# Start of an eight-core encoder trunk: positions loaded ahead of x, validity behind the modulation units, and the two modulation units of a block finished one after the other between pieces of the products

## The chip, the cores and the metric

One Trainium2 chip. The same program runs on eight cores, each with its own 128 tokens of the sequence and a halo before them; the cores don't talk to each other. The metric is the device time of the slowest core in microseconds (us), lower is better. One execution was taken by the hardware profiler.

## The reference

Two layers, both with RMSNorm and a modulation (shift, scale, gate) computed from a vector `c`. The start of the kernel, with which this case deals, computes:

```
c_act = silu(c)
mod = c_act @ ada_w[i] + ada_b[i]                 # 1024 x 6144 per layer
sh1, sc1, g1, sh2, sc2, g2 = split(mod, 6)
h = rmsnorm(x, norm1_w[i]) * (1.0 + sc1) + sh1
proj = h @ w_in                                   # layer 0: q, k, v of attention
cos, sin = rope_cos_sin(positions)                # rotate q and k
scores = where(valid, q @ k, -inf)                # keys of the window that exist
```

Then come attention with sinks, its output projection, a gated convolutional FFN, and a second layer with a gated linear recurrence in place of attention.

## The kernel before

**Layout.** Activations lie with the model dimension on partitions: `x` is 128 x 8 x 320 (`KT` = 8 slices of the 1024 features, `WIN` = 320 tokens with the halo). A product with split weights takes three matmuls for each slice (`w_hi*in_hi`, `w_hi*in_lo`, `w_lo*in_hi`). ScalarE makes the high half of each weight tile (L378), VectorE the low half (L383), GpSimd that of every fourth tile (tile 3 is the first of them).

**The start.** SyncE issues all loads from one queue. `start_sync` gives their order: `vec` (all the small vectors), two halves of `x`, the identity, modulation units 0 and 1, positions, validity, weight tiles 0 to 2, modulation units 2 to 7. A unit is 1 MB of the modulation matrix in one of four buffers (`ADA_RING` = 4); so the load of unit u waits until TensorE has used unit u - 4.

The first norm's shift and scale are made in four blocks b of 256 features (`ADA_UNITS` = 4, `BLOCK_K` = 2 slices): unit 2b is the shift, unit 2b+1 the scale of that block. A unit goes through four steps:

- `block_pe` on TensorE (L565): 16 matmuls of the unit with silu(c), into a PSUM bank;
- `block_copy` on VectorE (L574): that bank to SBUF;
- `block_sum` on TensorE (L579): two transposing sums over the copied rows;
- `block_finish` on VectorE (L588, and for the scale L593, `gain`): the bias is added, the gain is formed.

With both done, `dve_apply` scales the block's two slices (L710), ScalarE adds the shift and rounds to the high half (`in_hi`, L680), VectorE makes the low half (L692), and TensorE can run that block's share of the first three products K, V and Q (tiles 0, 1, 2; `front_products`, L927: 6 matmuls for each tile, 18 for each block). In TensorE's program the products of block b-1 stand behind `block_pe` of unit 2b. Each engine runs its own program in order, and semaphores tie them.

VectorE's program starts with `angle()` and `sine()` (L866 to L874), which wait for the positions (`s_pos`), reduce the rotary angles and leave the arguments of the sine and cosine for ScalarE (L842, L843). Then four instructions make `bias`, the mask to be added to the scores, from `valid` (L884). Only then do the block steps come. Behind the blocks stand a sign for `sin` (L897) and the rotation of k (L1087 to L1090).

Of the kernel before, what the change touches and what calls it, by code (L numbers as in the profile page):

```python
# [201 lines left out]
def trunk(nc, window, x_blocks, pos_blocks, valid_blocks, vec_in, ada_in, w_in, ident_in, masks_in, out, rings):  # L202
# [11 lines left out]
    with ctx:  # L214
# [556 lines left out]
        def window_program(x_src, pos_src, valid_src, first):  # L771
# [18 lines left out]
            def start_sync(sp):  # L790
                if first:
                    setup.sync(sp)
                    half = KT // 2 * WIN
                    for i in range(2):
                        sp.dma_start(x[:].rearrange("p k n -> p (k n)")[:, i * half:(i + 1) * half],
                                     x_src[:, i * half:(i + 1) * half]).then_inc(s_x[i], 16)
                    setup.sync_ident(sp)
                    ada.load(sp, 0)
                    ada.load(sp, 1)
                    sp.dma_start(pos_i[:], pos_src).then_inc(s_pos, 16)  # L800
                    sp.dma_start(valid[:], valid_src).then_inc(s_valid, 16)
                else:
                    row = slice((RING_BLOCKS - 2) * BLOCK - CHUNK, RING_BLOCKS * BLOCK)
                    sp.dma_start(pos_i[:], pos_src.rearrange("b n -> (b n)")[row].partition_broadcast(P))\
                        .then_inc(s_pos, 16)
                    sp.dma_start(valid[:], valid_src.rearrange("b n -> (b n)")[row].partition_broadcast(P))\
                        .then_inc(s_valid, 16)
                    before, halo, own = (x_src[RING_BLOCKS - 3 + b].rearrange("p (k n) -> p k n", k=KT)
                                         for b in range(3))
                    sp.dma_start(x[:, :, 0:HALO], before[:, :, BLOCK - CHUNK:]).then_inc(s_x[0], 16)  # L810
                    sp.dma_start(x[:, :, HALO:OWN], halo).then_inc(s_x[0], 16)
                    sp.dma_start(x[:, :, OWN:], own).then_inc(s_x[0], 16)
                if first:
                    for n in range(FRONT_TILES):
                        ws.load(sp, n)
                    for u in range(2, FIRST_UNITS):
                        ada.load(sp, u)

            def stream_sync(sp):

# [29 lines left out]
            def start_dve(dve, st):  # L850
                magic = 1.5 * 2.0 ** 23
                parts = two_pi_parts()
                pi32 = 3.1415925

                def reduce_angle(dst, src, unit, shift):

                    st.link(dve.tensor_scalar(turns[:], src, 1.0 / (2 * np.pi * unit), shift, ALU.mult, ALU.add))
                    st.link(dve.tensor_scalar(turns[:], turns[:], magic, None, ALU.add))
                    st.link(dve.tensor_scalar(turns[:], turns[:], magic, None, ALU.subtract))
                    for c in parts:  # L860
                        st.link(dve.scalar_tensor_tensor(dst, turns[:], -c * unit, src, ALU.mult, ALU.add))
                        src = dst

                def angle():
                    dve.wait_ge(s_pos, 16)
                    st.link(dve.tensor_copy(ang[:], pos_i[:]))  # L866
                    st.link(dve.tensor_scalar(ang[:], ang[:], vec[:, C_FREQ:C_FREQ + 1], None, ALU.mult))
                    reduce_angle(ang[:], ang[:], 4096.0, 0.0)

                def sine():  # L870
                    reduce_angle(sin[:], ang[:], 1.0, 0.0)
                    st.link(dve.tensor_scalar(sin[:], sin[:], pi32, -pi32, ALU.min, ALU.max))

                    dve.scalar_tensor_tensor(cos[:], sin[:], -1.0, sin[:], ALU.mult, ALU.max).then_inc(s_ang, 1)  # L874

                if first:
                    setup.vector(dve)
                angle()
                sine()
                if first:  # L880
                    setup.vector_ready(dve)
                dve.wait_ge(s_valid, 16)
                for c in range(Q_CHUNKS):
                    dve.tensor_scalar(bias[:, c], valid[:, CHUNK * c:CHUNK * c + KEYS], 1e30, -1e30,  # L884
                                      ALU.mult, ALU.add).then_inc(s_bias_ready, 1)
                for b in range(ADA_UNITS):
                    if first:
                        ada.block_copy(dve, 2 * b)
                        ada.block_copy(dve, 2 * b + 1)
                        ada.block_finish(dve, 2 * b)  # L890
                        ada.block_finish(dve, 2 * b + 1)
                    n_attn.dve_apply(dve, st, block_ks(b))
                    if b == 0:
                        ws.lo_to(dve, FRONT_TILES - 1)
                ws.lo_to(dve, AHEAD - 1)
                dve.wait_ge(s_rope, 1)
                st.link(dve.tensor_scalar(sin[:], sin[:], vec[:, C_SIGN:C_SIGN + 1], None, ALU.mult))  # L897

            def start_pe(pe):
                if first:  # L900
                    setup.tensor(pe)
                for k in range(KT):
                    n_attn.pe_total(pe, k)
                for b in range(ADA_UNITS):
                    if first:
                        ada.block_pe(pe, 2 * b)
                    if b > 0:
                        front_products(pe, b - 1)
                    if first:
                        ada.block_pe(pe, 2 * b + 1)  # L910
                        ada.block_sum(pe, 2 * b)
                        ada.block_sum(pe, 2 * b + 1)
                front_products(pe, ADA_UNITS - 1)

            def front_products(pe, b):

                for n in range(FRONT_TILES):
                    s = n % W_RING
                    lo, w = (0, WIN) if n < T_Q else (Q0, QW)
                    cut = slice(lo, lo + w)  # L920
                    if b == 0:
                        ws.wait(pe, n)
                    for k in block_ks(b):
                        if n == 0:
                            pe.wait_ge(n_attn.in_ready, k + 1)
                        for j, (a, h) in enumerate(((w_hi, in_hi), (w_hi, in_lo), (w_lo, in_hi))):
                            ins = pe.matmul(bank(n)[:, 0:w], a[s][:, k], h[:, k, cut], start=(k == 0 and j == 0),  # L927
                                            stop=(k == KT - 1 and j == 2), skip_group_check=True)
                    if b == ADA_UNITS - 1:
                        ins.then_inc(ws.done, 1)  # L930
# [1111 lines left out]
```

## Time and profile before

| | us |
|---|---|
| median of 3 runs | 672.94 |
| lowest and highest run | 654.41, 697.45 |
| the profiled execution | 656.69 |
| its span (slowest core, first to last instruction) | 655.1 |
| spans of the eight cores | 645.6 to 655.1 |
| TensorE busy on the slowest core | 584.6 |
| VectorE busy | 432.2 |
| ScalarE busy | 291.4 |
| GpSimd busy | 77.7 |

The span is what the trace shows; the execution's own time has 1.6 us around it. Busy times overlap between engines. All rows below are of core 1, the slowest, and their times count from the start of its span.

### The profile page before, as it was taken

Reading aid. Unit: us, or ns where it says so; the run is one execution under the profiler, and the core shown is the slowest. Engines: PE = TensorE matmul, PEld = TensorE weight load, DVE = VectorE, ACT = ScalarE, POOL = GpSimd, SP = SyncE. Lnnn points to the kernel's source line nnn. Section 1 sums busy time; section 2 is a strip of 40 time slices with the busy share of each in tenths; the row PEclk is TensorE's granted clock in tenths of the full one; section 3 lists DMA queues with packets and bytes.
Section 4 is the critical chain, followed back from the end, with each engine's and each line's share of the span. In section 5 each row is a group of like instructions: output and inputs, shape, how many; then the busy total and the mean of one; then the engine's idle time right before and its main releaser. Section 6 shows DMA issues by size and latency. Waiting matters only on the chain.

```text
span 655.1 us, 12088 instructions; the slowest of 8 cores (645.6 to 655.1 us)
## 1 busy us (share of the span) xinstructions
PE 584.6 (89%) x4930; PEld 554.8 (85%) x4930; DVE 432.2 (66%) x783; ACT 291.4 (44%) x553; POOL 77.7 (12%) x47
## 2 busy tenths in 40 slices
PE   3488898997999999999999799779979799999992
PEld 2267675886999999999998799779979799999992
DVE  0757886337998998989975657838956544633332
ACT  5514665525655445454566779612441232212222
POOL 1001331111112123213131022000000000000000
PEclk9698899996999999999999699979978799999997
DMA  8989876595798888895464152596945989998801
GB/s 243 339 253 318 266 251 194 175 319 182 211 306 282 270 282 230 265 304 192 162 201 161 55 170 99 165 319 207 351 180 186 336 271 328 336 318 297 304 5 37
DMA packets 36398, 153.40 MB, mean 234 GB/s; under 512 B 3952, under 2 KB 5488, under 8 KB 30192
## 3 DMA queue, kind: packets, MB, share of 16 engines
q1 hardware_dynamic: 36336, 152.57, 71.4%
q8 instruction: 40, 0.66, 0.4%
q14 instruction: 22, 0.18, 0.1%
HBM read 152.03 MB, written 0.52 MB: 233 GB/s over the span
## 4 chain that ended last, share of the span: by engine, by line
PE 59%; DVE 22%; ACT 7%; DMA 5%; issue 5%; SPq 0%; POOL 0%; DVEq 0%; ACTq 0%
PE ps L414 19%; PE ps L423 16%; PE ps L1294 6%; PE ps L1289 6%; DVE ada_acc L498 5%; DVE w_hi_lo L383 3%; DMA v_windows<-in_pos_win 2%; DMA w_raw<-in_w 2%; PE ps L927 2%; ACT w_hi_lo L378 2%; PE ps L662 2%; PE ps L512 2%; PE ps L527 1%; DVE AT L1683 1%; PE ps L432 1%
## 5 line engine op out<-in xcount | busy, mean ns | idle before, releaser
L414 PE MATMUL ps<-in_hi_lo,w_hi_lo 128*128 128x256 f32 x1416 | 185.6, 292 | 8.5 <-DVE in_hi_lo L692 4.3
L414 PEld LDWEIGHTS ps<-in_hi_lo,w_hi_lo 128*128 128x128 f32 x1416 | 179.4, 198 | 12.9 <-issue 10.1
L383 DVE TENSOR_TENSOR w_hi_lo<-w_raw,w_hi_lo 128x1024 fp32r<-128x1024 f32 x75 | 98.7, 1330 | 21.5 <-ACT w_hi_lo L378 21.4
L378 ACT ACTIVATE w_hi_lo<-w_raw 128x1024 fp32r<-128x1024 f32 x100 | 102.9, 1050 | 5.2 <-DMA w_raw<-in_w 4.8
L423 PE MATMUL ps<-in_full,w_late 128*128 128x130 f32 x832 | 100.8, 280 | 3.2 <-DVE in_full L688 3.2
L383 POOL TENSOR_TENSOR w_hi_lo<-w_raw,w_hi_lo 128x1024 fp32r<-128x1024 f32 x25 | 67.5, 2699 | 288.4 <-ACT w_hi_lo L378 288.4
L423 PEld LDWEIGHTS ps<-in_full,w_late 128*128 128x128 f32 x832 | 98.2, 194 | 3.5 <-issue 3.3
L1333 ACT ACTIVATE ua<-ps,vec 128x254 f32<-128x254 f32 (+1 forms) x44 | 22.6, 513 | 143.2 <-PE ps L423 63.9
L1294 PE MATMUL ps<-g_hi_lo,w_hi_lo 128*128 128x254 f32 x528 | 65.4, 280 | 2.2 <-DVE g_hi_lo L1365 2.2
L1294 PEld LDWEIGHTS ps<-g_hi_lo,w_hi_lo 128*128 128x128 f32 x528 | 63.4, 189 | 2.8 <-issue 2.7
L498 DVE SCALAR_TENSOR_TENSOR ada_acc<-ada_raw,cond_silu,ada_acc 128x1024 f32<-128x1024 f32 x28 | 52.4, 1870 | 0.6
L1375 DVE SCALAR_TENSOR_TENSOR ua<-ps,vec,ua 128x254 f32<-128x254 f32 (+1 forms) x44 | 18.2, 415 | 44.9 <-ACT ua L1333 44.7
L1289 PE MATMUL ps<-g_full,w_late 128*128 128x128 f32 x352 | 42.5, 275 | 0.0
L1289 PEld LDWEIGHTS ps<-g_full,w_late 128*128 128x128 f32 x352 | 40.8, 192 | 0.0
L1333 ACT ACTIVATE ub<-ps,vec 128x254 f32<-128x254 f32 (+1 forms) x44 | 22.4, 509 | 35.3 <-PE ps L423 29.9
L657 ACT ACTIVATE squares<-x 128x256 f32<-128x256 f32 (+3 forms) x40 | 14.7, 385 | 45.0 <-DVE x L1228 35.9
L1375 DVE SCALAR_TENSOR_TENSOR ub<-ps,vec,ub 128x254 f32<-128x254 f32 (+1 forms) x44 | 18.3, 416 | 22.3 <-ACT ub L1333 19.4
L662 PE MATMUL ps<-squares,ones 128*128 128x256 f32 (+3 forms) x80 | 20.9, 392 | 10.8 <-ACT squares L657 10.6
L498 DVE SCALAR_TENSOR_TENSOR ada_late_acc<-ada_late_raw,cond_silu,ada_late_acc 128x1024 f32<-128x1024 f32 x21 | 26.9, 1282 | 2.9 <-issue 2.2
L662 PEld LDWEIGHTS ps<-squares,ones 128*128 128x128 f32 x80 | 13.6, 205 | 16.0 <-issue 13.4
L432 PE MATMUL ps<-w_hi_lo,in_hi_lo 128*128 128x256 f32 x192 | 23.5, 284 | 2.1 <-DVE w_hi_lo L383 2.1
L432 PEld LDWEIGHTS ps<-w_hi_lo,in_hi_lo 128*128 128x128 f32 x192 | 23.2, 192 | 2.3 <-DVE w_hi_lo L383 2.3
(201 smaller groups left out, 730.1 us busy)
## 6 DMA issues: line engine op xcount, KB each, us to landing
w_raw<-in_w SPq DMA_DIRECT2D x108, 512.0 KB, 5.8
w_late<-in_w SPq DMA_DIRECT2D x82, 512.0 KB, 8.6
ada_raw<-in_ada SPq DMA_DIRECT2D x36, 1024.0 KB, 8.4
ada_late_raw<-in_ada SPq DMA_DIRECT2D x12, 1024.0 KB, 7.6
x<-in_x_win SPq DMA_DIRECT2D x2, 640.0 KB, 7.3
out<-x SPq DMA_DIRECT2D x2, 256.0 KB, 2.4
vec<-in_vec SPq DMA_DIRECT2D x1, 257.5 KB, 3.6
v_windows<-in_pos_win SPq DMA_DIRECT2D x1, 160.0 KB, 13.8
```

The source lines that it names most:

```text
L378: act.activation(w_hi[n % W_RING], self.raw(n), ACT.Copy).then_inc(self.hi_ready, 1)
L383: eng.tensor_tensor(w_lo[n % W_RING], self.raw(n), w_hi[n % W_RING].bitcast(F32), ALU.subtract).then_inc(ready, 1)
L414: ins = pe.matmul(ps, a[s][:, k], b[:, k, cut], start=(k == 0 and j == 0), stop=(k == KT - 1 and j == 2))
L423: ins = pe.matmul(ps, w[:, k], inputs[:, k], start=(k == 0), stop=(k == KT - 1))
L432: ins = pe.matmul(ps[:, i], a[:, k, t:t + P], w_hl[:, s:s + 2, half, k], start=(i == 0 and k == 0 and j == 0), stop=(k == KT - 1 and j == ...
L498: ins = dve.scalar_tensor_tensor(acc, w, cond[:, k:k + 1], acc, ALU.mult, ALU.add)
L657: act.activation(squares[k % 3][:, 0:self.w], x[:, k, self.cut], ACT.Square).then_inc(self.sq_ready, 1)
L662: pe.matmul(self.ps, ones[:], squares[k % 3][:, 0:self.w], start=(k == 0), stop=(k == KT - 1))\
L1289: ins = pe.matmul(self.acc(d), ws.raw(n)[:, d], g_full[:, g], start=opens, stop=ends, skip_group_check=True)
L1294: ins = pe.matmul(self.acc(d), w[s][:, d], h[:, g, 0:self.w], start=(opens and j == 0), stop=(ends and j == 2), skip_group_check=True)
L1333: act.activation((ua, ub)[side][f % 2][:, 0:w], src, ACT.Identity, bias=self.col(conv_b, side, f), scale=self.col(conv_w + 2 * 2 * FT, sid ...
L1375: st.link(dve.scalar_tensor_tensor(dst, src[:, 1:1 + w], self.col(conv_w + 2 * FT, side, f), dst, ALU.mult, ALU.add))
```

## The change

The load of the positions moves from behind unit 1 to the place right behind `vec`, ahead of `x`. The load of validity moves from there to behind the last of the eight first modulation units. The four instructions that make `bias` from it, and their wait, move from ahead of the blocks to the end of the start stage on VectorE. In each block, VectorE copies and finishes unit 2b before it turns to unit 2b+1 (before: copy, copy, finish, finish), and TensorE sums unit 2b behind the K share of the former block's products, runs the V share, then `block_pe` of unit 2b+1, then the Q share, then the sum of unit 2b+1. No instruction of the computation is added or taken away.

```diff
             def start_sync(sp):
                 if first:
                     setup.sync(sp)
+                    sp.dma_start(pos_i[:], pos_src).then_inc(s_pos, 16)
                     half = KT // 2 * WIN
...
                     ada.load(sp, 0)
                     ada.load(sp, 1)
-                    sp.dma_start(pos_i[:], pos_src).then_inc(s_pos, 16)
-                    sp.dma_start(valid[:], valid_src).then_inc(s_valid, 16)
...
                     for u in range(2, FIRST_UNITS):
                         ada.load(sp, u)
+                    sp.dma_start(valid[:], valid_src).then_inc(s_valid, 16)
...
                 sine()
                 if first:
                     setup.vector_ready(dve)
-                dve.wait_ge(s_valid, 16)
-                for c in range(Q_CHUNKS):
-                    dve.tensor_scalar(bias[:, c], valid[:, CHUNK * c:CHUNK * c + KEYS], 1e30, -1e30,
-                                      ALU.mult, ALU.add).then_inc(s_bias_ready, 1)
                 for b in range(ADA_UNITS):
                     if first:
-                        ada.block_copy(dve, 2 * b)
-                        ada.block_copy(dve, 2 * b + 1)
-                        ada.block_finish(dve, 2 * b)
-                        ada.block_finish(dve, 2 * b + 1)
+                        for u in (2 * b, 2 * b + 1):
+                            ada.block_copy(dve, u)
+                            ada.block_finish(dve, u)
                     n_attn.dve_apply(dve, st, block_ks(b))
                     if b == 0:
                         ws.lo_to(dve, FRONT_TILES - 1)
                 ws.lo_to(dve, AHEAD - 1)
                 dve.wait_ge(s_rope, 1)
                 st.link(dve.tensor_scalar(sin[:], sin[:], vec[:, C_SIGN:C_SIGN + 1], None, ALU.mult))
+                dve.wait_ge(s_valid, 16)
+                for c in range(Q_CHUNKS):
+                    dve.tensor_scalar(bias[:, c], valid[:, CHUNK * c:CHUNK * c + KEYS], 1e30, -1e30,
+                                      ALU.mult, ALU.add).then_inc(s_bias_ready, 1)
...
                     if first:
                         ada.block_pe(pe, 2 * b)
                     if b > 0:
-                        front_products(pe, b - 1)
+                        front_products(pe, b - 1, T_K, T_V)
+                    if first:
+                        ada.block_sum(pe, 2 * b)
+                    if b > 0:
+                        front_products(pe, b - 1, T_V, T_Q)
                     if first:
                         ada.block_pe(pe, 2 * b + 1)
-                        ada.block_sum(pe, 2 * b)
+                    if b > 0:
+                        front_products(pe, b - 1, T_Q, FRONT_TILES)
+                    if first:
                         ada.block_sum(pe, 2 * b + 1)
-                front_products(pe, ADA_UNITS - 1)
-
-            def front_products(pe, b):
-
-                for n in range(FRONT_TILES):
+                front_products(pe, ADA_UNITS - 1, T_K, FRONT_TILES)
+
+            def front_products(pe, b, first_tile, end):
+
+                for n in range(first_tile, end):
```

## Rows read from the trace of the kernel before

**Rows 1.** The page: busy time of each engine; shares of the chain that ended last.

```profile
PE 584.6 (89%) x4930; PEld 554.8 (85%) x4930; DVE 432.2 (66%) x783; ACT 291.4 (44%) x553; POOL 77.7 (12%) x47
...
PE 59%; DVE 22%; ACT 7%; DMA 5%; issue 5%; SPq 0%; POOL 0%; DVEq 0%; ACTq 0%
```

**Rows 2.** Spans and mean granted clock of the cores: the slowest.

```profile
core 1: 655.1 us, clock 0.944
```

**Rows 3.** The chain in order of time: start us, length us, what.

```profile
3.98 13.80 DMA v_windows<-in_pos_win
...
24.69 0.63 DVE key_bias L884 x4
```

**Rows 4.** Timeline, 16 to 35 us: start, length, engine, line, operation [idle before, releaser].

```profile
16.92 1.93 PE L565 MATMUL ps<-ada_raw,cond_silu_wide 128*32 128x256 f32 x32
...
25.23 0.75 DVE L574 COPY ada_rows<-ps 128x256 f32<-128x256 f32 x2
...
25.71 1.86 PE L579 MATMUL ps<-one_copy,ada_rows 128*128 128x1 f32 x8 [6.85 <-DVE ada_rows L574]
...
27.50 1.93 PE L565 MATMUL ps<-ada_raw,cond_silu_wide 128*32 128x256 f32 x16
...
28.00 1.01 DVE L710 SCALAR_TENSOR_TENSOR scaled<-x,gain,rstd 128x320 f32<-128x320 f32 x2
...
30.59 3.50 DVE L383 TENSOR_TENSOR w_hi_lo<-w_raw,w_hi_lo 128x1024 fp32r<-128x1024 f32 x3 [0.39 <-ACT w_hi_lo L378]
31.87 4.15 PE L927 MATMUL ps<-in_hi_lo,w_hi_lo 128*128 128x320 f32 x18 [2.44 <-DVE w_hi_lo L383]
34.01 0.42 DVE L574 COPY ada_rows<-ps 128x256 f32<-128x256 f32 x1
```

**Rows 5.** Timeline, 38 to 53 us: from one block's scaling to the next.

```profile
38.60 1.01 DVE L710 SCALAR_TENSOR_TENSOR scaled<-x,gain,rstd 128x320 f32<-128x320 f32 x2
...
47.53 2.76 PE L927 MATMUL ps<-in_hi_lo,w_hi_lo 128*128 128x320 f32 x18 [1.22 <-DVE in_hi_lo L692]
47.86 0.42 DVE L574 COPY ada_rows<-ps 128x256 f32<-128x256 f32 x1
50.22 1.07 PE L565 MATMUL ps<-ada_raw,cond_silu_wide 128*32 128x256 f32 x16
51.22 1.22 PE L579 MATMUL ps<-one_copy,ada_rows 128*128 128x1 f32 x8
...
52.87 1.01 DVE L710 SCALAR_TENSOR_TENSOR scaled<-x,gain,rstd 128x320 f32<-128x320 f32 x2
```

**Rows 6.** Loads of units 2 and 3: duration ns of issue, start us; us to landing.

```profile
L473 SPq DMA_DIRECT2D ada_raw<-in_ada x1: 582/582/582, 7.5 to 7.5; - x1
...
DMA to landing us min/median/max: 18.5/18.5/18.5
...
L473 SPq DMA_DIRECT2D ada_raw<-in_ada x1: 695/695/695, 8.1 to 8.1; - x1
...
DMA to landing us min/median/max: 21.3/21.3/21.3
```

**Rows 7.** DMA issues, 0 to 60 us: engine, count, KB each, us to landing.

```profile
ident<-in_ident SPq DMA_DIRECT2D x1, 64.0 KB, 8.0
```

**Rows 8.** Stretches: us, each engine's busy us and count, TensorE clock, DMA share, GB/s.

```profile
22.00:24.00 2.00, 0.00 (x0) 0.00 (x0) 1.86 (x5) 0.00 (x0) 0.00 (x0) 0.50 1.04 336
...
36.00:38.00 2.00, 1.99 (x25) 1.32 (x24) 0.58 (x2) 0.00 (x0) 0.00 (x0) 1.00 0.35 143
...
54.70:58.90 4.20, 4.20 (x20) 4.18 (x21) 2.93 (x6) 1.62 (x3) 2.37 (x1) 0.60 0.95 353
```

**Rows 9.** Timeline, 54 to 59 us: GpSimd's first weight split and VectorE beside it.

```profile
54.99 0.38 DVE L897 TENSOR_SCALAR rope_sin<-rope_sin,vec 128x320 f32<-128x320 f32 x1
...
55.52 2.37 POOL L383 TENSOR_TENSOR w_hi_lo<-w_raw,w_hi_lo 128x1024 fp32r<-128x1024 f32 x1 [52.84 <-ACT w_hi_lo L378]
...
56.61 1.63 DVE L1087 TENSOR_TENSOR k_swap<-k_raw,rope_sin 128x320 f32<-128x320 f32 x1 [1.24 <-ACT k_raw L1062]
...
58.27 0.49 DVE L1088 TENSOR_TENSOR k_raw<-k_raw,rope_cos 128x320 f32<-128x320 f32 x1
```

## The prediction made from it

> **What bounds the kernel now.** First the page: TensorE is busy 89% of the span and carries 59% of the chain that ended last, VectorE 22% [rows 1]. So most of the kernel is TensorE's work, and an edit of the start can only move that work earlier. The change touches nothing behind the start stage; so next I read the chain in order of time for the first microseconds of the slowest core [rows 2]. It doesn't run through TensorE there. It runs through the load of the positions, issued at 3.98 and landed at 17.78 since it queues behind `x` and two units, then through VectorE's angle work up to 24.69 (6.9 us of it), then through the four mask instructions of 0.63 us [rows 3]. Only then is the first unit copied, at 25.23, though TensorE had units 0 and 1 ready at 16.92 + 1.93 = 18.85; it stood idle for 6.85 us in front of the sums [rows 4]. That is the stall the change is aimed at. The other thing to see is what comes behind it: weight splits on VectorE from 30.59 to 34.09, products from 31.87 [rows 4], then three blocks that repeat every 7.1 us: (52.87 - 38.60) / 2 = 7.14 [rows 5].
>
> **Positions first.** The 160 KB of the positions now pass ahead of `x` and the identity. Units 2 and 3 land at 7.5 + 18.5 = 26.0 and 8.1 + 21.3 = 29.4, so 1024 KB pass in 3.4 us, 301 KB for each us [rows 6]; 160 KB take 0.53 us, about the length of one issue (0.58 and 0.70 us for the units [rows 6]). The identity, on which TensorE's first work waits, landed after 8.0 us [rows 7], and everything that TensorE does up to unit 0 moves by about 0.5 us (bounds 0 and 1.0): unit 0 starts at 17.4 instead of 16.92. The positions land near 5 us and the 6.9 us of angle work end near 12 us, wholly beside the norm. This work leaves the path.
>
> **Block 0.** From 17.4: `block_pe` 0.97 (half of 1.93 [rows 4]), copy 0.42 [rows 5] with 0.04 for the signal, sum 0.54 (TensorE's two sums take 1.22 together [rows 5]), `block_pe` of unit 1 1.0, copy 0.46, sum 0.62, and 0.40 for the two small instructions of the finish. That gives 21.85 for the first scaling, which was at 28.00 [rows 4]: 6.1 us earlier. Doing copy, sum and finish unit by unit costs one copy more in a row (0.46) here than both copies ahead would.
>
> **What is late next.** Three things, and this is where most of the 6.1 us could be lost again.
> First, unit 2. It stands in TensorE's program ahead of the first products. It landed at 26.0 and was used at 27.50, so nobody waited [rows 4, 6]. Without validity ahead of it, it lands 0.5 us earlier, at 25.5, but TensorE is now free at 21.5. It waits about 4 us, and the K products of block 0 can start at 25.5 + 1.0 to 1.9 = 26.5 to 27.4, which is 4.5 to 5.4 us earlier than 31.87.
> Second, the splits. The first low half was ready 31.83 - 28.00 = 3.8 us after the scaling, now at 25.7: not the last. But the copy of unit 2 stands on VectorE behind all three splits, at 34.01 - 28.00 = 6.0 after the scaling, so it ends at 28.3. This is a new wait: the sum of unit 2 now stands on TensorE ahead of V, so V and Q and unit 3 are queued behind a copy that is behind the splits. With the K products (six of 18, 0.92 of 2.76 at the full clock [rows 5], 1.85 at half) ending at 27.4 to 29.2, the sum of unit 2 starts at 28.3 to 29.2.
> Third, unit 3 lands at 28.9 and is wanted behind V: no wait.
> From there to the next scaling: sum 0.54, V 0.92, unit 3 1.0, Q 0.92, sum 0.62, finish 0.40, together 4.4 at the full clock, and 2.2 to 2.6 more when the sum, V and unit 3 run at the low one. So the second scaling comes at 32.7 to 36.2; before, it was at 38.60 [rows 5].
> The clock decides between these. Its granted value was 0.50 (1.2 GHz) at 22 to 24 us, after TensorE had stood idle from 18.85, and 1.00 (2.4 GHz) at 36 to 38, after it had been busy from 31.87 on [rows 4, 8]. An idle time of 2.2 us ahead of the last block's products was followed by 0.60 on average [rows 8], and the 1.22 us between blocks was not followed by a longer product group: 2.76 us [rows 5]. A new idle time of 4 us lies beyond both, so I expect the low level again, over K, the sum and perhaps half of V, and take 34.0: 4.6 us earlier (bounds 2.4 and 5.9).
>
> **Blocks 2 and 3.** From one scaling to the next TensorE does the same instructions: 18 products, two units, two sums. Copy 2b+1 (0.46) was hidden behind the sum of 2b (0.54) and is now hidden behind Q (0.92). Copy 2b ended at 48.28, and K ends at 47.53 + 0.92 = 48.45 [rows 5]: it is there in time, by 0.2 us only. What the trace of before doesn't show is a switch between sums and products in the middle of a group. The nearest rows bound it: products to unit (47.53 + 2.76 = 50.29 against 50.22) and unit to sum (51.29 against 51.22) leave no gap [rows 5], so near nothing; above, a copy that comes 0.5 us late in each block. I take 0.1 a block, 0.2 in all (bounds 0 and 1.0).
>
> **The mask at the end.** The four mask instructions, 0.63 us [rows 3], now stand between L897, which ended at 55.37, and the rotation of k at 56.61, ahead of which VectorE had idled 1.24 us [rows 9]. So taken alone they are hidden. Validity, issued once unit 7's buffer is free, lands long before, with a queue that takes about 10 us. But GpSimd's first split starts at 55.52 and runs to 57.89, and the rotation beside it took 1.63 us where L1088, the same operation on as many elements, took 0.49 just after [rows 9]: VectorE was held until GpSimd was done. Most of the mask instructions will be issued after 55.52. If they are held too, three of them (0.47) run behind 57.89 and push the rotation by 0.5. If they go first, GpSimd is pushed by 0.5, and the rotation with it. VectorE's chain bounds the scores there, so it costs 0.5 (bounds 0 and 0.63).
> The Trainium skill ("SBUF — State Buffer", section "Who interferes with whom") says that VectorE in a two-port mode, which `tensor_scalar` can enter, and GpSimd exclude each other for a whole instruction, whoever issues first; the row of L1087 agrees for an instruction with two SBUF inputs. By this rule the moved mask is not free; if it didn't hold for this form, the term would be 0 and the sum 0.5 us lower.
>
> **The sum.** 4.6 - 0.2 - 0.5 = 3.9 us, bounds 2.4 - 1.0 - 0.63 = 0.8 and 5.9. Later stages are reached 3.9 us sooner; the loads go along, as SyncE's next issues wait for the units' use. Against the profiled execution, 656.69 - 3.9 = 652.8. That one is near the lowest of the three runs (654.41), and their median, 672.94, is 16 us above it with no change in the kernel; the same saving on the median would give 669.0. I predict for an execution like the profiled one.
>
> **The rivals.**
> *Full gain.* TensorE's clock holds, K starts at 26.5, and the mask isn't held: 5.9 us, 650.8. For it: the units at 17 to 22 keep TensorE busier. Against it: 4 us of idle behind them.
> *The gain is given back.* The 1 MB units decide: if units 2 to 5 land later than worked out, each block waits for its unit, and the start ends as before: 656 (0 to 1.5 us gained). For it: the queue moves 301 KB per us and is full up to 30 us [rows 6, 8]. Against it: units 4 and 5 are asked for as soon as units 0 and 1 are used, no later than 2 us behind before; and at 36 to 38 us its share was 0.35 [rows 8], so it has slack to catch up.
> *Slower.* TensorE stays at 1.2 GHz through blocks 2 and 3, because its work is now cut up by waits for VectorE's copies. At the low level a unit takes 1.93 instead of 1.07 and the sums 1.86 instead of 1.22 [rows 4, 5]; 18 products about 5.5 instead of 2.76. A block is then longer by 2.7 + 1.7 + 0.6 = 5.0. Two blocks cost 10.0, against 3.9 saved: 6.1 slower, 662.8. It decides from one block held low on: 5.0 outweighs 3.9. Against it: between blocks TensorE still works 6 us on end, and the clock was back after 4 us of work from 31.87.
>
> **How the numbers follow.** Forecast (651 to 656): 0.60. Full gain (648 to 651): 0.13. Given back (655 to 658): 0.15. Slower (659 to 665): 0.07. Something unseen: 0.05. A change of 2% is 13 us, about what a measurement of this kernel can tell from no change; none of these cases reaches it, so faster by over 2% has 0.04, slower 0.04, and the rest is within. The likeliest case's own range is 648 to 658 (the full gain and the given-back end, each widened by the 2.3 us between the profiled and the lowest run); since two of the three runs of before lie 16 us and more above the profiled one with nothing changed, the range for the time reaches up to 672, where the sum on the median lies too.
>
> **What would show it.** Right: L866 at about 5 us; the first L574 before 19 us; a wait of TensorE for unit 2's load at 21.5 to 25.5; a wait of the third L579 pair for L574 near 28 us; the second L710 pair near 34; then steps of 7.1 to 7.3; L1087 beginning about 0.5 later behind L897 than before, with L884 held beside GpSimd. Wrong: if the second scaling is not earlier than 37, the units or the clock took the gain; if the blocks are over 8 us apart, the sums wait for copies or the clock is low; if the start ends 4 us earlier and the span doesn't, a later stage waits for something that the start doesn't set.

## The result and the profile after

Faster, by half a per cent: the ratio to the kernel before is 0.9947 (95% interval 0.9925 to 0.9969), that is 3.5 us (2.0 to 4.9) of the 656.69 against which the sum was made. The median of the 16 executions of the changed kernel that enter the ratio is 651.8 us. The forecast was 3.9 us and 652.8. A second set of runs of the same kernel gave 0.9929 (0.9892 to 0.9965). Ratios leave out executions in which the cores of a die ran at a lower granted clock than the rest, and none is given where too few others were left, but for "block 1 alone" and the two "combined" kernels the runs of the kernel before that stood beside them all took 672.9 us or more, so that these three ratios compare executions with half of the cores or more at about 0.91 on either side.

The page after, busy time and shares of the chain, answers to [rows 1]:

```profile
PE 587.7 (90%) x4930; PEld 555.6 (85%) x4930; DVE 432.8 (66%) x783; ACT 290.7 (44%) x553; POOL 76.9 (12%) x47
...
PE 59%; DVE 22%; ACT 7%; issue 5%; DMA 4%; SPq 0%; POOL 0%; DVEq 0%; ACTq 0%
```

The slowest core is another one now, with a lower mean clock than the one of before [rows 2]:

```profile
core 4: 653.8 us, clock 0.941
```

The instructions are the same and the shares hardly moved; the change has to be read in the first 60 us. The chain of this core there, in place of [rows 3]:

```profile
2.63 8.89 DMA ident<-in_ident
...
11.77 6.97 PE ps L662 x16
...
28.45 1.22 DVE w_hi_lo L383
...
30.06 1.01 PE ps L579 x4
```

The positions and the mask are gone from it. In their place stand the identity's load and the norm's totals, and further down the last weight split and, behind it, the sum of unit 2: both new waits. The load of unit 2 isn't in the chain of this core: TensorE waited for it, but the copy behind the splits came later still. The timeline of core 4, for [rows 4]:

```profile
19.92 0.42 DVE L574 COPY ada_rows<-ps 128x256 f32<-128x256 f32 x1 [8.14 <-PE ps L565]
20.39 0.61 PE L579 MATMUL ps<-one_copy,ada_rows 128*128 128x1 f32 x4 [0.65 <-DVE ada_rows L574]
...
23.58 1.01 DVE L710 SCALAR_TENSOR_TENSOR scaled<-x,gain,rstd 128x320 f32<-128x320 f32 x2
...
25.43 1.93 PE L565 MATMUL ps<-ada_raw,cond_silu_wide 128*32 128x256 f32 x16 [2.27 <-DMA ada_raw<-in_ada]
26.17 3.50 DVE L383 TENSOR_TENSOR w_hi_lo<-w_raw,w_hi_lo 128x1024 fp32r<-128x1024 f32 x3 [0.39 <-ACT w_hi_lo L378]
27.45 1.97 PE L932 MATMUL ps<-in_hi_lo,w_hi_lo 128*128 128x320 f32 x6
29.59 0.42 DVE L574 COPY ada_rows<-ps 128x256 f32<-128x256 f32 x1
30.06 1.01 PE L579 MATMUL ps<-one_copy,ada_rows 128*128 128x1 f32 x4 [0.64 <-DVE ada_rows L574]
...
32.81 1.94 PE L565 MATMUL ps<-ada_raw,cond_silu_wide 128*32 128x256 f32 x16
```

The reader sees, in this order: the first copy at 19.9 and not 25.2; TensorE waiting for unit 2's load up to 25.43 (forecast 25.5), then the K products; then 0.64 us of TensorE waiting for the copy of unit 2, which stands behind the splits. And from 25.43 up to unit 4, which ended near 38.8, nearly every matmul takes about twice its time: unit 3 took 1.94 where it was 1.07. Not every core waited for that copy: cores 0, 3 and 6 didn't, the other five did, for 0.51 to 0.64 us.

Since cores differ, all further stage times are medians over the eight cores, each read from that core's timeline as the start of the instruction named:

```
start in us, median of 8 cores      before  changed
L662   totals of the squares begin   10.28   11.77
L593   first gain                    27.24   23.40
L927   first products (after: L932)  31.30   27.87
L593   second gain                   38.65   36.00
L593   fourth gain                   53.20   49.92
L1088  rotation, 2nd instr. (L1093)  58.80   55.91
```

So 3.8 us are saved at the first gain, 3.4 at the first products, only 2.65 at the second gain, 3.3 at the fourth, and 2.9 where the rotation of k has passed GpSimd's split (3.3 in the mean over the cores).

### The profile page after: what moved, and what is told of

It is laid out like the page before. It is cut to its first block, busy times and chain, and to the rows that moved or that the text cites. A ratio compares the mean times of both kernels' runs of the same rounds, so it can differ in the third digit from the quotient of the medians.

```text
span 653.8 us, 12089 instructions; the slowest of 8 cores (639.0 to 653.8 us)
## 1 busy us (share of the span) xinstructions
PE 587.7 (90%) x4930; PEld 555.6 (85%) x4930; DVE 432.8 (66%) x783; ACT 290.7 (44%) x553; POOL 76.9 (12%) x47
## 4 chain that ended last, share of the span: by engine, by line
PE 59%; DVE 22%; ACT 7%; issue 5%; DMA 4%; SPq 0%; POOL 0%; DVEq 0%; ACTq 0%
PE ps L414 18%; PE ps L423 15%; PE ps L1299 6%; PE ps L1294 6%; DVE ada_acc L498 5%; DVE w_hi_lo L383 4%; PE ps L662 3%; DMA w_raw<-in_w 2%; ACT w_hi_lo L378 2%; PE ps L512 2%; PE ps L932 2%; DMA ident<-in_ident 1%; DMA ada_late_raw<-in_ada 1%; PE ps L432 1%; PE ps L527 1%
## 5 line engine op out<-in xcount | busy, mean ns | idle before, releaser
L414 PE MATMUL ps<-in_hi_lo,w_hi_lo 128*128 128x256 f32 x1416 | 183.6, 290 | 8.7 <-DVE in_hi_lo L692 4.5
L414 PEld LDWEIGHTS ps<-in_hi_lo,w_hi_lo 128*128 128x128 f32 x1416 | 177.2, 196 | 13.2 <-issue 10.1
L498 DVE SCALAR_TENSOR_TENSOR ada_acc<-ada_raw,cond_silu,ada_acc 128x1024 f32<-128x1024 f32 x28 | 50.3, 1795 | 0.6
L662 PE MATMUL ps<-squares,ones 128*128 128x256 f32 (+3 forms) x80 | 21.2, 396 | 12.0 <-DMA ident<-in_ident 11.8
L498 DVE SCALAR_TENSOR_TENSOR ada_late_acc<-ada_late_raw,cond_silu,ada_late_acc 128x1024 f32<-128x1024 f32 x21 | 26.9, 1283 | 2.7 <-issue 1.3
L432 PE MATMUL ps<-w_hi_lo,in_hi_lo 128*128 128x256 f32 x192 | 25.0, 294 | 2.1 <-DVE w_hi_lo L383 2.1
L432 PEld LDWEIGHTS ps<-w_hi_lo,in_hi_lo 128*128 128x128 f32 x192 | 24.7, 203 | 2.3 <-DVE w_hi_lo L383 2.3
```

What stands on the lines that cost most here:

```text
L414: ins = pe.matmul(ps, a[s][:, k], b[:, k, cut], start=(k == 0 and j == 0), stop=(k == KT - 1 and j == 2))
L432: ins = pe.matmul(ps[:, i], a[:, k, t:t + P], w_hl[:, s:s + 2, half, k], start=(i == 0 and k == 0 and j == 0), stop=(k == KT - 1 and j == ...
L498: ins = dve.scalar_tensor_tensor(acc, w, cond[:, k:k + 1], acc, ALU.mult, ALU.add)
L662: pe.matmul(self.ps, ones[:], squares[k % 3][:, 0:self.w], start=(k == 0), stop=(k == KT - 1))\
```

## The experiments

Twelve runs. The ratio of one such run is uncertain by 0.2 to 0.9%, so where less is at stake the verdict goes by the stage times. First the change was parted in two.

**Loads and mask alone**, blocks as before:

```diff
-                        for u in (2 * b, 2 * b + 1):
-                            ada.block_copy(dve, u)
-                            ada.block_finish(dve, u)
+                        ada.block_copy(dve, 2 * b)
+                        ada.block_copy(dve, 2 * b + 1)
+                        ada.block_finish(dve, 2 * b)
+                        ada.block_finish(dve, 2 * b + 1)
```

and on TensorE unit 2b, 18 products, unit 2b+1, both sums, as before.

> Loads and mask as in the changed kernel, block steps (both copies, both finishes, both sums together, 18 products in one piece) as before. Theory: the saving comes from the positions' load. The first gain is formed near 23.0, about 0.4 earlier than in the changed kernel (the two copies overlap), and the whole lies 0.4 to 0.7% below the kernel before (ratio 0.993 to 0.996), within 1 us of the changed kernel. Rival, that doing unit by unit with products between carries the saving: ratio 0.999 or more, at least 2.5 us above the changed kernel.

Measured: ratio 0.9919 (0.9868 to 0.9969). First gain 21.21, second 33.82, fourth 49.08. The first half of the theory holds, and more: without the new block order the second gain comes 2.2 us earlier than in the changed kernel. The first gain was 2.2 earlier too, not 0.4: 0.8 since unit 0 began earlier in this execution (17.89 against 18.68), and 1.4 by the order (3.3 us from there to the gain, against 4.7). But at the fourth gain only 0.8 of the 2.2 us was left (49.08 against 49.92), as four of the eight cores had one block of 8.6 to 8.7 us, where the others had 7.13 and the new order has 6.95. So at the point where the start stage ends, the old block order was ahead by 0.8 us and not by 2.2.

**Blocks alone**, that is the changed kernel with the loads of positions and validity back behind unit 1 and the mask back behind the angle work.

> Block steps as in the changed kernel, loads and mask as before. Theory: the positions still land near 17 and the first copy starts near 24.7; unit by unit costs about 0.5 before the first scaling, and the cut-up products give back 0.2 in each of two blocks at the full clock, so the ratio to the kernel before is 0.999 to 1.001. Rival, that the interleaving carries the saving: 0.995 or less.

Measured: ratio 1.0026 (0.9985 to 1.0066). First gain 30.00 against 27.24, second 43.11 against 38.65, fourth 57.02 against 53.20. The rival is out. But the loss in the start was 3.8 us, well over the 0.5 foreseen. Core 1 of this kernel shows why:

```profile
24.68 1.01 PE L579 MATMUL ps<-one_copy,ada_rows 128*128 128x1 f32 x4 [6.81 <-DVE ada_rows L574]
25.62 1.93 PE L565 MATMUL ps<-ada_raw,cond_silu_wide 128*32 128x256 f32 x16
...
28.10 1.01 PE L579 MATMUL ps<-one_copy,ada_rows 128*128 128x1 f32 x4 [0.55 <-DVE ada_rows L574]
```

In the old order TensorE had done unit 1 before, while VectorE was still at the angle work. Now unit 1 itself (1.93) stands between the two sums. I had costed one copy more in a row and forgotten the unit. That explains 2.8 us at the first gain; block 1, where the sum of unit 2 again waited for its copy (0.64 on core 1), adds 1.7, and blocks 2 and 3 give back 0.6.

**Positions behind the identity** (changed kernel, one load moved):

```diff
                     setup.sync(sp)
-                    sp.dma_start(pos_i[:], pos_src).then_inc(s_pos, 16)
...
                     setup.sync_ident(sp)
+                    sp.dma_start(pos_i[:], pos_src).then_inc(s_pos, 16)
                     ada.load(sp, 0)
```

> The changed kernel with the positions' load behind x and the identity, ahead of unit 0. The squares' totals then start near 10.3 instead of 11.8, the first gain is formed near 22.0 instead of 23.4. Theory: unit 2 still lands near 25.4, so the first products start where they did (27.9) and the second gain is at most 0.6 earlier (36.0 to 35.4); total 0 to 0.6 us below the changed kernel. Rival, that the late identity is the whole of what the forecast missed: 1.2 to 1.5 us below.

Measured: ratio 0.9894 (0.9840 to 0.9947). Totals from 10.18, first gain 21.34, first products 26.93, second gain 33.31, fourth 47.23. The second gain is 2.7 us earlier than in the changed kernel, which neither theory nor rival allowed. Core 3 of this kernel:

```profile
27.15 1.97 PE L932 MATMUL ps<-in_hi_lo,w_hi_lo 128*128 128x320 f32 x6
28.27 0.42 DVE L574 COPY ada_rows<-ps 128x256 f32<-128x256 f32 x1
28.92 0.57 PE L579 MATMUL ps<-one_copy,ada_rows 128*128 128x1 f32 x4
29.35 1.12 PE L932 MATMUL ps<-in_hi_lo,w_hi_lo 128*128 128x320 f32 x6
```

The copy of unit 2 is through (28.69) before the K products are, so the sum follows them without a wait, and V runs at the high level (1.12 against 1.95). The missing wait is common to seven of the eight cores; the high level is not. On core 0 of the same execution there was no wait either, and V still ran low:

```profile
29.12 0.85 PE L579 MATMUL ps<-one_copy,ada_rows 128*128 128x1 f32 x4
29.83 1.95 PE L932 MATMUL ps<-in_hi_lo,w_hi_lo 128*128 128x320 f32 x6
```

In the medians the sum of unit 2 began 1.4 us earlier than in the changed kernel (28.65 against 30.08), with unit 2 itself used 0.9 earlier (25.07 against 26.01), and from that sum to the gain 1.3 us less went by (4.7 against 5.9). So an earlier first gain moves the copy out of the way. That it also brings the clock back earlier was seen on three cores and not on four others, and isn't shown.

**The mask in a gap** of VectorE, between the finish of unit 6 and the copy of unit 7:

```diff
+                            if u == FIRST_UNITS - 1:
+                                mask_bias(dve)
                             ada.block_copy(dve, u)
                             ada.block_finish(dve, u)
...
```

(`mask_bias` holds the wait for validity and the four instructions, which are taken from their place behind the sign.)

> The changed kernel with the four mask instructions between the finish of unit 6 and the copy of unit 7, where VectorE waits for TensorE. Theory: beside GpSimd's split they hold the rotation of k by 0.4 (from the sign of the sine to the second instruction of the rotation 3.67 in the changed kernel); in the gap they cost nothing and that stretch is 3.25 again, total 0.4 us below the changed kernel. Rival, that the mask is hidden in either place: the stretch stays 3.6 and the total the same.

Measured: from the sign to the second instruction of the rotation 3.69 in the changed kernel, 3.28 here (on core 1: 58.07 - 54.37 = 3.70; 56.51 - 53.23 = 3.28); ratio 0.9944 (0.9858 to 1.0029), too wide to show 0.4 us. The mask after, on core 4, held beside GpSimd, and in the gap on core 1:

```profile
54.42 2.84 DVE L895 TENSOR_SCALAR key_bias<-valid 128x128 f32<-128x128 f32 x4
```

```profile
47.58 0.62 DVE L853 TENSOR_SCALAR key_bias<-valid 128x128 f32<-128x128 f32 x4
```

The same four instructions take 2.84 us in the one place and 0.62 in the other. Here is core 4 of the changed kernel again, the least, middle and longest ns of the four, and GpSimd's split beside them:

```profile
L895 DVE TENSOR_SCALAR key_bias<-valid x4: 212/222/2423, 54.4 to 57.0; 128x128 f32<-128x128 f32 x4
```

```profile
54.53 2.37 POOL L383 TENSOR_TENSOR w_hi_lo<-w_raw,w_hi_lo 128x1024 fp32r<-128x1024 f32 x1 [51.86 <-ACT w_hi_lo L378]
```

One of the four is held for the whole length of the split, and the others take 0.22 each. The theory holds by the stage times. On core 2 of this kernel block 2 took 10.5 us, at the low level: on one core, the "slower" rival came.

**TensorE kept busy** ahead of unit 2:

```diff
+                    if first and b == 1:
+                        for _ in range(3):
+                            pe.matmul(bank(4)[:, 0:WIN], ones[:], squares[(KT - 1) % 3][:, 0:WIN], start=True, stop=True)
                     if first:
                         ada.block_pe(pe, 2 * b)
```

> The changed kernel with three further matmuls (128x320, on the ones and an old square, into a PSUM bank that nobody reads) on TensorE ahead of unit 2, where it waits for that unit's load. Theory: the low clock from about 25 us on is what stretched the part from the first products to the second gain; kept busy up to unit 2, TensorE stays at the high level, the sum of unit 2 still waits for its copy at 30.0, and the second gain comes near 34.0 in the median instead of 36.0, total about 2 us below the changed kernel. Rival, that the waits behind unit 2 (for the splits and the copy) bring the low level anyway: the second gain at 35.5 or later, total unchanged.

Measured: second gain 35.62, no ratio. Four stretches of core 4 (clock third from the end):

```profile
24.00:30.00 6.00, 3.38 (x27) 1.89 (x25) 5.44 (x8) 3.87 (x5) 0.00 (x0) 1.00 1.02 337
30.00:32.00 2.00, 1.65 (x10) 1.65 (x10) 0.46 (x2) 0.00 (x0) 0.00 (x0) 0.81 0.98 328
32.00:34.00 2.00, 2.00 (x18) 0.61 (x17) 0.00 (x0) 0.00 (x0) 0.00 (x0) 0.50 0.95 311
34.00:36.00 2.00, 2.00 (x22) 1.68 (x22) 0.63 (x3) 0.00 (x0) 0.00 (x0) 0.84 0.91 344
```

On this core the extra work did keep the high level up to 30 us (0.50 in the changed kernel). It did so on five cores; on cores 0 to 2 the three matmuls themselves ran low (3.1 to 3.4 us against 1.86), and the level rose before the K products. K took 1.15 on all eight, against up to 1.97. Then it fell after all, after 1.51 us of waiting for the first split and 1.46 for the copy of unit 2. On six of eight cores V ran low again. The rival holds in the second gain: keeping TensorE busy at one wait moved the low stretch behind the next. Its half on the total stays open.

**Block 1 alone in the old order** (units 2 and 3; blocks 0, 2 and 3 as changed):

```diff
-                    if first:
+                    if first and b != 1:
                         ada.block_sum(pe, 2 * b)
...
+                    if b == 1:
+                        front_products(pe, b - 1, T_Q, FRONT_TILES)
                     if first:
                         ada.block_pe(pe, 2 * b + 1)
+                        if b == 1:
+                            ada.block_sum(pe, 2 * b)
...
```

and on VectorE both copies, then both finishes, for units 2 and 3.

> The changed kernel with only block 1 (units 2 and 3) in the old order: products in one piece, then unit 3, then both sums. Theory: in that block the sum of unit 2 ahead of V makes TensorE wait for a copy that stands behind three splits; without it the second gain comes 1.5 to 2 us earlier (34.0 to 34.5 instead of 36.0), total 1.5 to 2 us below the changed kernel. Rival, that the later gain against the kernel with the old block order comes from block 0, where copy, sum and finish run one after the other (2.2 us later first gain): the second gain stays within 0.5 of 36.0.

Measured: ratio 0.9913 (0.9891 to 0.9936); first gain 23.18, second 34.33, fourth 48.25. As the theory says, the new order of block 1 costs 1.7 us at the second gain. This run takes the wait for the copy and the cut into pieces away together.

**Block 0 alone in the old order** (blocks 1 to 3 as changed; on VectorE the two copies ahead of the two finishes for b = 0, on TensorE unit 0, unit 1, both sums).

> The changed kernel with only block 0 in the old order. Theory: first gain at 21.2 instead of 23.4, so the splits and the copy of unit 2 behind them end near 27.6, before TensorE is through with the K products that unit 2's load holds; no wait ahead of V, second gain 33.8 to 34.5, total 1.5 to 2 us below the changed kernel. Rival, that the sum of unit 2 ahead of V costs in block 1 whatever comes ahead of it: second gain 35.3 or later.

Measured: ratio 0.9908 (0.9869 to 0.9946); first gain 21.45, second 34.97, fourth 48.87. Between theory and rival: the second gain is 1.0 us earlier than in the changed kernel, and 1.15 later than with all blocks old (33.82). Six of the eight cores had no wait ahead of the sum of unit 2, as the theory wanted. But V ran high on cores 3, 4 and 6 alone, where the block took 11.8 to 11.9, and low on the others, where it took 13.3 to 13.6. So what stays with the cut-up block is again time at the low level, on three of those five cores without a wait ahead of that sum; why they stayed low is open.

**Combined**, in two steps. First: positions behind the identity, all blocks old, mask between the two copies of the last block.

> What the runs so far favour, together: positions behind x and the identity but ahead of unit 0, validity last, blocks all in the old order, mask between the two copies of the last block. Theory: first gain near 19.8 (21.2 with the positions ahead of x, less 1.4), first products held by unit 2's load near 26.9, second gain 33.0 to 33.5, the stretch from the sign to the rotation 3.3; total 0.6 to 0.9% below the kernel before and 1 to 3 us below the changed kernel. Rival, that the idle time ahead of unit 2, now longer, only lengthens the time at the low clock: second gain at 34 or later, no better than the old block order with the positions ahead of x (33.8).

Measured: 0.9921 (0.9899 to 0.9944); first gain 20.35, first products 27.35, second gain 33.60. The first gain is 0.9 earlier than with the positions ahead of `x`, the second 0.2: the wait for unit 2's load (5.07 us on core 4) takes the difference. The second gain lies just above the theory's band and below the rival's: nearly all of the earlier start is lost to that wait. From the first products to the second gain about as much time went by as with "loads alone" (6.25 against 6.13), so the longer idle time cost next to nothing on top.

Then with unit 2 loaded ahead of two weight tiles:

```diff
-                    for n in range(FRONT_TILES):
+                    ws.load(sp, 0)
+                    ada.load(sp, 2)
+                    for n in range(1, FRONT_TILES):
                         ws.load(sp, n)
-                    for u in range(2, FIRST_UNITS):
+                    for u in range(3, FIRST_UNITS):
                         ada.load(sp, u)
```

> The combined kernel with the load of unit 2 ahead of weight tiles 1 and 2. Theory: unit 2 lands near 22 and TensorE no longer waits for it; the first products then wait for the first low half of the weights at 19.8 + 3.9 = 23.7, and V and Q for tiles 1 and 2, which land near 25 and 26.7; the second gain comes 1.5 to 2.5 us earlier than in the combined kernel. Rival, that the weight tiles' later landing takes it back: splits end as late as or later than before, second gain within 0.5 of the combined kernel's.

Measured: 0.9896 (0.9868 to 0.9925); first products 24.98 (2.4 earlier), second gain 32.38 (1.2 earlier). On core 4 unit 2 now begins at 21.45, and the first products wait for a split:

```profile
21.45 1.42 PE L565 MATMUL ps<-ada_raw,cond_silu_wide 128*32 128x256 f32 x16 [1.46 <-DMA ada_raw<-in_ada]
...
24.72 4.59 PE L935 MATMUL ps<-in_hi_lo,w_hi_lo 128*128 128x320 f32 x18 [1.85 <-DVE w_hi_lo L383]
```

The 1.2 us is less than the theory gave. Cores 2 and 3 had a granted clock of about 0.80 from 30 us on in this execution (a unit took 1.26 us, elsewhere 1.07); on the six others the second gain came at 31.9 against 33.3, 1.4 earlier, just under the theory's band. The rival is out. V and Q did not wait for the later tiles: the splits of tiles 1 and 2 ended near 25.8 and 26.9, and TensorE was busy throughout, at the low level:

```profile
24.70:28.00 3.30, 3.28 (x12) 3.28 (x13) 2.57 (x3) 0.60 (x1) 0.00 (x0) 0.50 1.00 340
```

The 18 products took 4.3 to 5.3 us over the cores where they took 3.3 to 4.6 before the move of unit 2: a part of what the earlier start gave went to the low level.

**Blocks 2 and 3 alone in the new order**, on the kernel before.

> The kernel before with only blocks 2 and 3 in the new order. Theory: at the high level a block takes 6.95 instead of 7.13, and no core shows a block of 8 or more, so from the second to the fourth gain 13.9 instead of 14.3 to 15.6; the start is 0.4 to 0.9 shorter, total ratio 0.998 to 1.000. Rival, that the shorter blocks came from the earlier start: 7.1 or more each, total the same.

Measured: no ratio. Five cores have blocks of 6.95, but on cores 1, 3 and 5 block 2 took 9.8 to 9.9, at the low level. Core 1:

```profile
40.34 1.97 PE L944 MATMUL ps<-in_hi_lo,w_hi_lo 128*128 128x320 f32 x6 [1.22 <-DVE in_hi_lo L692]
42.11 0.85 PE L579 MATMUL ps<-one_copy,ada_rows 128*128 128x1 f32 x4
```

So half the theory falls. At the high level the new order saves 0.18 a block (6.95 for 7.13). It does not keep the clock up, and where the level falls it is the dearer one: the three long blocks of the kernel before took 8.4 to 8.5. In both kernels the long blocks are on the three cores where the level had come back last in the block ahead, during unit 3 (1.56 to 1.68 us there; 1.07 to 1.34 on the others). In all kernels together a block 2 or 3 of over 8 us was rarer in the new order (on 5 of 80 cores, three of them here) than in the old (12 of 32). As this run has it on three cores, like the kernel before, whether the order has a part in that is not shown.

**The best version** joins what held: positions behind the identity, unit 2 early, validity last, blocks 0 and 1 old, 2 and 3 new, mask in the gap.

> Positions behind x and the identity, unit 2 ahead of weight tiles 1 and 2, validity last, blocks 0 and 1 in the old order, blocks 2 and 3 in the new one, mask between the copies of the last block. Theory: second gain near 32.4 as in the combined kernel with unit 2 ahead; then two blocks of 6.95 (not 7.13, and without the longer blocks of some cores there), third minus second gain and fourth minus third 6.95 on all cores; the start is shorter than in the changed kernel by 3.5 to 4.5, the total 0.5 to 0.9% below it. Rival, that the level of the clock moves on as it likes: blocks above 7.5 on some cores, total less than 0.3% below the changed kernel.

Measured: ratio 0.9849 (0.9799 to 0.9899) to the kernel before; first gain 20.46, second 32.12, fourth 46.05, rotation 51.65. The changed kernel ran beside it:

> The changed kernel once more, on the same chip as the best version. Both theories: ratio to the kernel before 0.993 to 0.997; second gain 35.5 to 36.3 in the median, blocks 2 and 3 6.95 each.

Measured: 0.9929, second gain 36.15, fourth 50.06, rotation 56.07. Against this the best version's start is 4.4 us shorter and its total 0.8% (0.9849 / 0.9929 = 0.9919), at the upper end of what was expected; one of its cores still had a block of 9.85, as the rival has it. The two intervals just touch, so the stage times say more here than the ratios.

## Why the prediction was right, and where it was not

**The stall and what replaces it: right.** The positions were on the path, left it, and unit 2's load came next. It was used at 25.43 on core 4 and at 26.0 in the median (forecast 25.5), the first products began at 27.45 on core 4, 27.87 in the median (forecast 26.5 to 27.4, so 0.5 past its end), and on five of eight cores the copy of unit 2 made TensorE wait ahead of V. "Loads alone" and "blocks alone" show that the whole saving is the loads': the new block order costs 0.8 us at the rotation when the loads are moved (55.91 against 55.08), and 3.8 when they aren't.

**Positions first: mis-sized.** The forecast was 0.5 us for what lies behind them. Measured 1.5: the totals began at 11.77 and not 10.28. I had taken the transfer (0.53) or the issue as one term. Both count: the identity was issued 0.48 later and took 8.9 us instead of 8.0 [rows 7]:

```profile
ident<-in_ident SPq DMA_DIRECT2D x1, 64.0 KB, 8.9
```

With the positions behind it the delay is gone (10.18), and the angle work still ends in time.

**Block 0: the order was costed, its stage wasn't read.** The forecast for the first scaling was 21.85; it came at 23.40 + 0.19 = 23.6, and the first copy, expected before 19, at 19.9. Unit 0 began at 18.68 and not at 17.4: 1.0 is the identity's part, and the rest lies in the totals, from whose start to unit 0 6.9 us went by where it had been 6.6. From unit 0 the chain took 4.9 us where 4.45 were worked out, with 0.65 and 0.55 us of waiting ahead of the sums on core 4. Against the old order the serial chain costs 1.4 us (4.7 against 3.3 from unit 0 to the gain); I had said 0.46, as if unit 1 still ran beside it.

**The second scaling: the step that failed.** 34.0 was taken out of 32.7 to 36.2. The median gain at 36.00 puts it at 36.2. Of the 2.2 us, 0.9 is what block 0 handed on: the copy of unit 2 stands 6.4 us behind the first scaling, so with that at 23.6 the sum of unit 2 began at 30.1 in the median, where 29.2 was the latest worked out. The other 1.3 is the term that was mis-sized, the time at the low clock, which I took to end within V: from that sum to the scaling 6.1 us went by, and not 4.8. On cores 6 and 1 of the same execution the first products began at 27.92 and 27.89, and the second gain was formed at 33.52 and 37.52. The clock from 30 to 36 us, core 6 and then core 1:

```profile
30.00:36.00 6.00, 4.79 (x52) 3.33 (x52) 3.02 (x9) 1.02 (x2) 0.00 (x0) 1.00 1.00 318
```

```profile
30.00:36.00 6.00, 5.63 (x30) 4.03 (x31) 0.91 (x3) 0.00 (x0) 0.00 (x0) 0.50 0.93 315
```

So 4.0 us lie between two cores: 0.5 is core 1's wait for the copy, the other 3.5 the level, as the same instructions on core 1 take up to twice as long. What decides when it comes back is not shown by these runs. An idle time of 2.3 us ahead of unit 2 and 0.6 ahead of its sum preceded the low stretch on core 4, but V also ran low on cores without the second wait ("positions behind the identity", "block 0 alone"). The gain there was thus 2.65 us and not 4.6.

**Blocks 2 and 3: wrong sign, small.** I charged 0.1 a block for the switches. At the high level a block became 0.18 shorter: 49.92 - 42.96 = 6.96 in the medians of the fourth and third gain, against 7.14 [rows 5]. Core 4, from products to sum:

```profile
46.73 1.17 PE L932 MATMUL ps<-in_hi_lo,w_hi_lo 128*128 128x320 f32 x6 [1.22 <-DVE in_hi_lo L692]
47.05 0.42 DVE L574 COPY ada_rows<-ps 128x256 f32<-128x256 f32 x1
47.74 0.50 PE L579 MATMUL ps<-one_copy,ada_rows 128*128 128x1 f32 x4
48.10 1.12 PE L932 MATMUL ps<-in_hi_lo,w_hi_lo 128*128 128x320 f32 x6
```

The sums alone take 0.34 and 0.35 of the chain where they took 0.54 and 0.62 back to back, and the cut products give back 0.3. The copy was in time, as worked out. Besides, three cores of before had a block of over 8 us at the low level and none of after. That the new order did this is not shown: with blocks 2 and 3 alone in the new order three cores had one again.

**The mask: right.** 0.4 us against 0.5. In the experiment on its place the term vanished. One instruction went ahead of the split, the second was held for 2.42 us, two ran behind it (I had counted three); the rotation, no longer held itself, took 0.48 and not 1.63. The rule of the Trainium skill ("SBUF — State Buffer", section "Who interferes with whom") that VectorE in a two-port mode and GpSimd shut each other out for a whole instruction agrees with these rows for `tensor_scalar` as well: 0.62 us alone, 2.84 us beside GpSimd's split. Nothing of the 1.24 us of idle time [rows 9] was of use to it.

**The sum.** 3.9 forecast; at the rotation 2.9 (median) or 3.3 (mean), in the whole 3.5 (2.0 to 4.9). Step by step: 1.95 too much at the second scaling, 0.83 too little in the blocks (14.55 from second to fourth gain became 13.92, where 0.2 more was forecast), 0.1 too little for the mask; 3.9 - 1.95 + 0.83 + 0.1 = 2.9. The forecast's saving of the start was 1 us too high; the interval of the whole contains both. The slower case didn't come in the profiled execution: on the two cores where the level came back last, block 2 took 7.6 us, and everywhere else 6.95. Blocks of 9.8 to 10.5 on some cores of other kernels in the new order show that single blocks at the low level do occur. The given-back case didn't come either: TensorE on core 4 waited for no load but unit 2's.

## What to carry to other kernels

When a stall goes, lay the new time of every engine against the landing times of what it needs next, as was done here; but work out the chain that replaces the stall once with all its instructions, units and hand-overs, not only with what the diff adds. A wait put into TensorE's program between groups of products costs its length, and while the level is low everything behind it takes up to twice as long: put it only where what it waits for is ready in any case (blocks 2 and 3), not where it stands behind other engines' long work (block 1). And compare kernels where the changed stage ends, not in its middle: a lead of 2.2 us at the second gain was 0.8 at the fourth. Small instructions moved into another engine's idle time may meet the one instruction there that shuts them out.

## What the runs showed of the hardware

- The level of the clock can differ between cores that run the same program. In one execution the second gain was formed between 33.52 and 37.52 us, with a granted clock of 1.00 on core 6 and 0.50 on core 1 from 30 to 36 us.
- In the blocks-2-and-3 experiment TensorE stood idle for 1.22 us ahead of block 2's products; on three cores those products ran at the low level (K took 1.97 us), on five they didn't (1.17). So the length of the last idle time alone doesn't tell whether the level falls.
- Three matmuls of no use kept the level at 1.00 up to 30 us on core 4, but two waits of 1.5 us later it fell.
- A load of 160 KB in front of the identity's delayed its landing by 1.4 us (8.9 + 0.48 against 8.0), with 0.48 of that in the issue.
- Beside a GpSimd `tensor_tensor` of 2.37 us, one `tensor_scalar` of VectorE took 2.42 us where its neighbours took 0.22.
